# Down weights of the later expert tiles requested by ScalarE instead of SyncE

**Profile.** The page is one execution under the profiler, slowest core; times in us unless marked ns, Lnnn a source line. Parts: engine busy times, 40 slices in busy tenths (PEclk is TensorE's granted clock), DMA queues, the critical chain, the costliest instruction groups (busy, mean ns, idle before and its releaser), DMA issues.

```text
span 672.4 us, 7000 instructions
## 1 busy us (share of the span) xinstructions
PE 584.8 (87%) x2755; PEld 287.5 (43%) x2755; DVE 218.0 (32%) x542; ACT 121.6 (18%) x289; POOL 59.9 (9%) x79
## 2 busy tenths in 40 slices
PE   3999799999999999999999947999988868697930
PEld 2887247445555444444445633333323323232310
DVE  3649797910121221323112261112111111111106
ACT  2320464001733226000012210111100101010100
POOL 9200001300000000000000001111111111110010
PEclk9999799999999999999999966999988979797985
DMA  9921005881110121130892292999999999999629
GB/s 235 242 83 51 13 21 173 99 163 64 62 63 23 41 63 62 63 125 0 329 424 90 77 412 98 379 415 420 419 419 420 419 421 419 421 420 422 289 62 357
DMA packets 46136, 147.57 MB, mean 219 GB/s; under 512 B 6096, under 2 KB 24064, under 8 KB 33808
## 3 DMA queue, kind: packets, MB, share of 16 engines
q1 hardware_dynamic: 38048, 132.13, 50.9%
q0 software_dynamic: 6416, 12.02, 7.7%
q10 hardware_dynamic: 1632, 2.88, 1.4%
HBM read 142.13 MB, written 13.07 MB: 231 GB/s over the span
## 4 chain that ended last, share of the span: by engine, by line
PE 59%; DMA 13%; SPq 12%; DVE 12%; issue 2%; ACT 1%; POOLq 0%; ACTq 0%; DVEq 0%
PE bank L1382 30%; PE bank L1694 9%; PE bank L1619 8%; SPq L495 4%; DMA hT<-in_w_expert_up 4%; DMA slot<-in_w_expert_up 4%; SPq L494 4%; PE bank L1720 4%; SPq L499 3%; DVE slot L991 3%; DMA xr<-in_x 2%; DVE slot L998 1%; PE bank L1677 1%; PE bank L1550 1%; DMA slot<-expert_rows 1%
## 5 line engine op out<-in xcount | busy, mean ns | idle before, releaser
L1382 PE MATMUL bank<-hT,ring 128*128 128x512 f32 x256 | 113.1, 597 | 0.0
L1694 PE MATMUL bank<-slot,gates 128*64 128x512 f32 x272 | 87.7, 645 | 19.8 <-DMA ring<-in_w_expert_up 9.9
L1382 PEld LDWEIGHTS bank<-hT,ring 128*128 128x128 f32 x256 | 47.6, 190 | 57.9 <-issue 57.8
L1694 PEld LDWEIGHTS bank<-slot,gates 128*64 128x64 f32 x272 | 25.6, 148 | 71.7 <-issue 68.6
L1330 DVE SCALAR_TENSOR_TENSOR gates<-bank,early,gates 128x256 f32<-128x256 f32 x16 | 7.7, 484 | 149.5 <-ACT gates L831 149.5
L1619 PE MATMUL bank<-ring,gates 128*128 128x512 f32 x128 | 55.6, 592 | 0.0
L599 POOL DMA_INDIRECT xs<-normed_rows,early x16 | 16.2, 1014 | 404.7 <-DVE early L1299 277.3
L1694 PE MATMUL bank<-free,gates 128*64 128x512 f32 x80 | 41.0, 661 | 8.6 <-DMA hT<-in_w_expert_up 8.6
L1382 PE MATMUL bank<-ring,hT 128*128 128x256 f32 x192 | 43.7, 390 | 1.8 <-DMA ring<-in_w_in 1.8
L1382 PE MATMUL bank<-slot,ring 128*128 128x512 f32 x96 | 42.8, 593 | 0.0
L1694 PE MATMUL bank<-hT,gates 128*64 128x512 f32 x80 | 41.0, 661 | 0.0
(11 more groups left out here) (270 smaller groups left out, 635.4 us busy)
## 6 DMA issues: line engine op xcount, KB each, us to landing
slot<-in_w_expert_gate SPq DMA_DIRECT2D x17, 1024.0 KB, 21.9
slot<-in_w_expert_up SPq DMA_DIRECT2D x17, 1024.0 KB, 26.2
slot<-in_w_expert_down SPq DMA_DIRECT2D x17, 1024.0 KB, 28.8
ring<-in_w_in SPq DMA_DIRECT2D x13, 1024.0 KB, 10.1
ring<-in_w_expert_down SPq DMA_DIRECT2D x10, 1024.0 KB, 28.4
free<-in_w_expert_gate SPq DMA_DIRECT2D x5, 1024.0 KB, 24.8
free<-in_w_expert_up SPq DMA_DIRECT2D x5, 1024.0 KB, 28.9
ring<-in_w_expert_gate SPq DMA_DIRECT2D x5, 1024.0 KB, 26.1
```

The lines of the kernel that those rows point to most:

```text
L1382: ins = pe.matmul(dst, lhsT, rhs, start=(n == 0), stop=(n == len(pairs) - 1))
L1694: ins = pe.matmul(gu[u % 2][r, :], xeT[:, u % 2, k, r], w[h][:, :, k, :], start=(k == 0), stop=(k == KD - 1))
```

**Starting point.**

| quantity | value |
|---|---|
| median of 3 runs | 675.49 us (674.9 to 677.03) |
| profiled execution, time / span | 674.15 us / 672.4 us |
| mean granted clock of TensorE in the span | 0.94 |
| PE busy | 584.8 us (87%) |
| DVE, ACT, POOL busy | 218.0, 121.6, 59.9 us |
| read from HBM | 142.13 MB |
| queue of SyncE (q1) | 132.13 MB |
| queue of ScalarE (q10) | 2.88 MB |

**Computes.**

```python
N_GROUPS = 4
EXPERTS_PER_GROUP = 8
TOP_K = 2
D_EXPERT = D_MODEL // 4          # 256, D_MODEL is 1024
...
    for grp in range(N_GROUPS):
        hid = (jax.nn.silu(jnp.einsum('td,edf->tef', t, w_gate[grp]))
               * jnp.einsum('td,edf->tef', t, w_up[grp]))
        y = y + jnp.einsum('tef,efd->td', hid * combine[:, grp, :, None], w_down[grp])
```

**Patch.** The requests for the down weights of tiles 3 to 15 (counted from 0) leave SyncE's program. ScalarE makes them instead, on its own DMA queue: after it has put away its half of tile i-1 it requests the down weights of tile i+2, whose slots tile i-1 had used. The order of the gate and up requests among themselves stays, and so do the requests of the first three tiles and those of the overflow path, which is not taken with this data.

```diff
@@ -474,6 +474,7 @@
         tiles = [divmod(i, 4) for i in range(TILES)]
+        ed = w_ed.rearrange("g e (p j) d -> (g e) p (j d)", j=2)
@@ -486,7 +487,6 @@
             eu = w_eu.rearrange("g e (p k) f -> (g e) p (k f)", k=KD)
-            ed = w_ed.rearrange("g e (p j) d -> (g e) p (j d)", j=2)
@@ -536,13 +536,9 @@
-            for i in range(3, TILES + 1):
-                if i < TILES:
-                    for h, s in enumerate(slots_of(*tiles[i])[0]):
-                        gate_and_up(s, 2 * i + h, i - 2)
-                if i > 3:
-                    for h, s in enumerate(slots_of(*tiles[i - 1])[0]):
-                        down_weights(s, 2 * i - 2 + h, i - 3)
+            for i in range(3, TILES):
+                for h, s in enumerate(slots_of(*tiles[i])[0]):
+                    gate_and_up(s, 2 * i + h, i - 2)
             overflow(sp, weights)
@@ -849,6 +845,10 @@
                 silu(*tiles[i])
                 if i:
                     half_out(*tiles[i - 1])
+                    if i + 2 < TILES:
+                        for h, s in enumerate(slots_of(*tiles[i + 2])[0]):
+                            act.wait_ge(dn_done, i)
+                            act.dma_start(dn_w[s], ed[2 * i + 4 + h]).then_inc(dn_in[s], 16)
```

**Outcome.** Run time went up by 1.6%.

The changed kernel takes 686.51 us (685.54 to 688.62), against 676.26 us (674.9 to 677.68) for the kernel before: 10.25 us more, ratio 1.0156, 95% interval 1.0122 to 1.0189. It is slower. One execution of the kernel before, among those beside the fifth experiment, took 2103.38 us at full clock, and the ratio there leaves it out.

The account below looks back on a forecast made before the run. The prediction took the full weight stream to bound the kernel from the fourth tile on; 6 us for overtaking down weights, nothing for SyncE's waits or ScalarE's requests, on 675.5 us measured gave 681.5 us, range 675.5 to 687.

Parts of the forecast that it names:

- What bounds the stretch: From the fourth tile on, the weight stream bounds the kernel, not TensorE; DMA engines full at 414 to 420 GB/s.
- SyncE's waits in the chain are worth nothing: Removing SyncE's waits and slow issues from the chain gives nothing, as they only mirror a full stream.
- ScalarE's part: ScalarE gets some 26 requests of about 0.4 us while it has slack: nothing.
- The down requests overtake: On their own queue, down requests share the engines with their tile's gate and up requests and overtake them; no bytes saved.
- the case in which the new queue wins no share: If the new queue won no share against the backlog, nothing would change; chance of same 0.14.
- How many bytes overtake: At the end, the last two down weights land first, delaying the last tile by at least 2.1 MB, 5.0 us; 6 taken.
- ragged tail: Stream's end, to 640 us: if the last gate and up weights inherit it, the delay is up to 10 us.
- When the last down weights are requested: With the change, the last two down weights are asked for at about 610 us and land first.
- The rival of a gain by two queues: Two queues keep engines fuller: 2% more rate over 208 us, 4 us back, about 672 us; chance of faster 0.13.

Follow-up runs that it names:

- the fifth experiment: Kernel before, all requests by SyncE, only the down weights of the tile before the last requested ahead of the last gate and up weights: 683.84 us, ratio 1.0124.

**Why the prediction named the right cause and too small a size.**

**Main cause.** The changed kernel is slower because, in a weight stream that is full, the down weights on ScalarE's queue overtake gate and up weights that TensorE needs earlier. Before the change, the down weights of the last two tiles, four transfers of 1.05 MB, landed behind the last up weights (629.5 us), at 631.9 to 640.6 us, hidden behind the last tile's products. With the change all four land ahead of them, and the last up weights come in last, at 640.0 us. The last weights of all land when they did, at 640.6 us before and 640.0 after. The shortest proof has no second queue at all: with SyncE still making every request and only those two pairs put ahead of the last gate and up weights, the last tile started at 640.7 us instead of 629.6 and the kernel took 688.55 us, against 686.51 for the change and 676.7 for the kernel before.

**What bounds the stretch: right.** The prediction held that the DMA engines are full from about 422 us and set the pace. The rate between 533 and 609 us was 420 GB/s before and after, so the second queue neither filled the engines better nor emptied them. The Trainium skill says the same on its page "DMA: Bandwidth & Descriptors", section "Issuing engines are not separate DMA queues": requests from several engines run on the same 16 DMA engines and interleave, and only the time to initiate them is saved. The trace agrees on the rate, 420 GB/s with one queue and with two.

**SyncE's waits in the chain are worth nothing: right.** The prediction gave nothing for taking SyncE's waits and slow issues out of the chain. SyncE's queue held 12% of the chain before and 1% after; its issues, often 2 us and more with 9 to 12 of its requests still to land, fell to 0.33 to 0.43 us for the most part. DMA's share rose from 13% to 27%. The wait changed its name and no time came of it. ScalarE's part, put at nothing too, was small: most of its requests took 0.33 to 0.45 us.

**The down requests overtake: right.** With a queue of their own the down requests were to share the engines with the gate and up requests and overtake them. They landed 10.5 us after the request instead of 28.8, and the up requests after 33.0 instead of 26.2 (medians of those into the `slot` buffers), so the case in which the new queue wins no share fell. The Trainium skill, on its page "DMA: Bandwidth & Descriptors", section "Queues, rings and completion order", says that each DMA engine takes turns between the queues that have work for it. The landings agree with it: the 26 down requests on the short queue took 9.6 to 16.2 us to land, the up requests on the long one up to 43.9 us.

**How many bytes overtake: wrong, and this is the step that failed.** The prediction counted only the last tile's pair of down weights as overtaking, 2.1 MB or 5.0 us, because the DMA moved just 2.0 MB after 629.5 us, when the last up weights had landed. It took 6 us, with 10 as the upper edge for a "ragged tail". But the down weights of the tile before the last (tile 14 of 0 to 15) stood behind the last gate and up weights too: SyncE requests gate and up of tile i and then down of tile i-1. One pair put ahead moved the start of the last tile by 4.9 us when ScalarE requested it and by 5.5 when SyncE did; two pairs moved it by 11.1. It is two pairs in the change, 10 us at 420 GB/s: in the traces 9.6 us of the growth came by the last tile's start. The mean rate at the end misled. A transfer has landed only when all of its sixteen parts have, and the parts are far from each other: when the last part of the last up weights landed, 28 of the 64 parts of the last four down transfers were in already, and 36 were not, an estimate of 2.4 MB. So some 2 MB were left to move, but they belonged to four transfers and not to two. The landings of the four requests, read one by one, would have shown it: all four were behind 629.5 us.

**When the last down weights are requested: wrong, at no cost.** The prediction had them asked for at about 610 us. ScalarE asked for them at 623.7 us, since the down product that frees their slots came 14.3 us later than in the kernel before (620.00 against 605.72 us). They still landed ahead of the last up weights, at 633.3 and 639.5 against 640.0 us.

**Cost of the clock: left out.** The prediction had no term for it. In the changed kernel TensorE was idle for 3.69 us ahead of the last tile, and its first sixteen products took 5.35 us instead of 3.65, at a mean granted clock of 0.67 in their first part (the third number from the end) against 1.00 before:

```profile
640.10:643.00 2.90, 2.87 (x10) 1.21 (x12) 0.00 (x0) 0.00 (x0) 0.00 (x0) 0.67 0.09 31
```

That is 1.7 us. The profiled executions then add up: the span grew from 672.4 to 684.9 us, 12.5 us; 0.9 were there before the stream began (first request at 421.73 instead of 420.85 us), 9.6 came until the last tile started, 1.7 from the clock, and 0.3 remain. The medians differ by less, 10.25 us, since single executions differ by a few microseconds.

**The rival of a gain by two queues: fell.** The strongest way to the other side was that two queues keep the engines fuller, 2% more rate or 4 us back. With 22 of the 26 down requests on ScalarE's queue and only the last two tiles' back behind the gate and up weights, the kernel took 679.51 us, 1.0041 (1.0015 to 1.0068) of the one before: no gain, and most of the loss gone. What remains, 2.8 us, goes with a third last tile that is still 9.4 us late; TensorE then needs 12.1 us or more per tile, so it can't catch up all of it before the end. That the overtaking alone made this tile late is argued and was not tried by itself. With only the last tile's pair back it took 679.95 us, and the last tile no longer waited for weights at all but started 12.35 us after the one before.

**Open.** Why the parts of a down transfer on SyncE's queue lay 13.8 to 15.0 us apart, those of the last up weights 6.6 us and those of the two down transfers that ScalarE requested at about 604 us only 0.8 and 1.3 us, no run here shows. Nor was it tried what the second queue would bring for gate and up weights.

**What to carry to other kernels.**

When a DMA stream is full, the order in which it lands is the schedule: count the bytes that stand ahead of the transfer which starts the last piece of compute, and keep what is needed later behind it. A second queue added no rate here; its requests landed ahead of the backlog of the first. If it has a use in such a stream, it is for what is needed first, which no run here tried. And to know what stands behind a transfer, follow the requests in queue order with the landing of each; the bytes that still move after it are too low a count. The requests of one queue don't land strictly in their order either: in the kernel before, gate weights requested at 598.20 us landed at 622.3, ahead of up weights that had been requested at 595.84 and landed at 624.5.

**What the runs showed of the hardware that was not expected.**

A wait that is lengthened can cost more than its length. After idle times of 5.65 and 7.64 us ahead of the last tile, its first sixteen products took 6.37 and 6.36 us instead of 3.65, and after 3.69 us they took 5.35. The granted clock was 0.57 in the stretch after 7.64 us, mostly the level of 1.2 GHz, and 1.00 where the wait had been 0.74 us. The cost does not follow the length of the wait alone: after 13.27 us, with both last pairs of down weights ahead, they took 5.27 us. And it counts only where nothing else is waited for: in the kernel before, the tile before the last ran at a granted clock of 0.50 from 613.5 to 619.5 us, after 4.16 us of idle time, and the last tile still had to wait 0.74 us for its weights. The Trainium skill describes such a gate with two levels, 1.2 and 2.4 GHz, on its page "TensorE: Matmul & The Clock Gate", section "What's actually happening"; the trace agrees with the two levels, 0.50 and 1.00 of the full clock.

Of two transfers requested within half a microsecond by one engine, the landings can lie far apart: in the changed kernel the last gate weights took 27.8 us and the up weights, requested 0.47 us later, 39.7 us. The last down pair, on the other queue, took 9.6 and 15.4 us.

The sixteen parts of one transfer can land far apart too: over 13.8 to 15.0 us for each of the last four down transfers of the kernel before, at 420 GB/s in all.
